# Two of the four weight block sums of each seven-product step on GpSimd instead of DVE

**Profile.** The page is one execution under the profiler, slowest core; times in us unless marked ns, Lnnn a source line. Parts: engine busy times, 40 slices in busy tenths (PEclk is TensorE's granted clock), DMA queues, the critical chain, the costliest instruction groups (busy, mean ns, idle before and its releaser), DMA issues.

```text
span 1562.2 us, 20733 instructions
## 1 busy us (share of the span) xinstructions
PE 1553.7 (99%) x7679; PEld 1312.3 (84%) x7679; DVE 1132.3 (72%) x1360; ACT 803.3 (51%) x958; POOL 33.7 (2%) x52
## 2 busy tenths in 40 slices
PE   9999999999999999999999999999999999999998
PEld 7878888888888888888888888888888888888887
DVE  5699867766676556655677777789867777787854
ACT  7355454444554544455455555544545555555643
POOL 5000110000000000000000000000000000000000
PEclk9999999999999999999999999999999999999999
DMA  8666665666655666666666666656666656666664
GB/s 264 205 175 189 199 174 167 196 184 187 200 183 173 198 201 196 183 183 178 188 186 194 174 183 204 197 180 211 208 186 187 197 166 200 196 193 190 192 199 150
DMA packets 157481, 297.37 MB, mean 190 GB/s; under 512 B 9655, under 2 KB 14499, under 8 KB 157408
## 3 DMA queue, kind: packets, MB, share of 16 engines
q1 hardware_dynamic: 156896, 296.13, 62.5%
q0 software_dynamic: 480, 0.26, 0.1%
q10 hardware_dynamic: 32, 0.01, 0.0%
HBM read 294.27 MB, written 2.10 MB: 190 GB/s over the span
## 4 chain that ended last, share of the span: by engine, by line
PE 95%; DVE 2%; ACT 1%; issue 1%; DMA 0%; SPq 0%; ACTq 0%; DVEq 0%
PE psum L568 21%; PE psum L595 16%; PE psum L597 16%; PE psum L596 16%; PE psum L574 11%; PE psum L557 4%; PE psum L559 4%; PE psum L558 4%; DVE w_lo L1431 1%; PE psum L771 0%; PE psum L720 0%; ACT w_hi L1060 0%; DMA xtok<-in_x 0%; PE psum L695 0%; PE psum L686 0%
## 5 line engine op out<-in xcount | busy, mean ns | idle before, releaser
L1431 DVE TENSOR_TENSOR w_lo<-raw,w_hi 128x1024 fp32r<-128x1024 f32 x547 | 664.0, 1222 | 349.2 <-ACT w_hi L1060 348.0
L1060 ACT CAST w_hi<-raw 128x1024 fp32r<-128x1024 f32 x546 | 569.6, 1049 | 578.7 <-PE psum L597 346.1
L568 PE MATMUL psum<-h_both,w_hi 128*128 128x512 f32 x1408 | 336.4, 391 | 0.0
L595 PE MATMUL psum<-w_hi,h_both 128*128 128x512 f32 x844 | 332.1, 394 | 0.2 <-DVE h_both L1479 0.2
L597 PE MATMUL psum<-w_hi,h_both 128*128 128x512 f32 x844 | 328.7, 389 | 0.0
L596 PE MATMUL psum<-w_lo,h_both 128*128 128x512 f32 x844 | 328.6, 389 | 0.0
L568 PEld LDWEIGHTS psum<-h_both,w_hi 128*128 128x128 f32 x1408 | 258.7, 188 | 50.3 <-DVE rB L1812 0.3
L597 PEld LDWEIGHTS psum<-w_hi,h_both 128*128 128x128 f32 x844 | 158.4, 188 | 33.4
L574 PEld LDWEIGHTS psum<-h_both,w_lo 128*128 128x128 f32 x1408 | 180.6, 191 | 6.9
L595 PEld LDWEIGHTS psum<-w_hi,h_both 128*128 128x128 f32 x844 | 158.5, 188 | 33.1 <-DVE h_both L1479 0.6
L596 PEld LDWEIGHTS psum<-w_lo,h_both 128*128 128x128 f32 x844 | 158.6, 188 | 31.7
(11 more groups left out here) (325 smaller groups left out, 1313.7 us busy)
## 6 DMA issues: line engine op xcount, KB each, us to landing
raw<-in_w_up SPq DMA_DIRECT2D x176, 512.0 KB, 3.8
raw<-in_w_gate SPq DMA_DIRECT2D x96, 512.0 KB, 3.7
raw<-in_w_in SPq DMA_DIRECT2D x89, 512.0 KB, 3.7
raw<-in_w_down SPq DMA_DIRECT2D x88, 512.0 KB, 4.7
raw<-in_w_out SPq DMA_DIRECT2D x32, 512.0 KB, 3.9
raw<-in_w_ple_gate SPq DMA_DIRECT2D x32, 512.0 KB, 4.5
raw<-in_w_moba_out SPq DMA_DIRECT2D x16, 512.0 KB, 4.6
raw<-in_w_conv_out SPq DMA_DIRECT2D x8, 512.0 KB, 4.2
```

Of the source, the lines that this page charges most:

```text
L568: mm = nc.tensor.matmul(wide[part][:, j, :], w_hi[:, c % RING, w], h_both[:, kt + k, :, :].rearrange("p h s -> p (h s)"), start=first and ...
L595: nc.tensor.matmul(o, sh, w_hi[:, c % RING, w], start=first and k == 0, stop=False, skip_group_check=True)
L1060: A.copy(w_hi[:, c % RING, :], raw[:, c % RING, :]).then_inc(chunk_high, 1)
L1431: V.tensor_tensor(w_lo[:, c % RING, :], raw[:, c % RING, :], w_hi[:, c % RING, :].bitcast(F32), ALU.subtract).then_inc(chunk_split, 1)
```

**Starting point.**

- time, median of 3 (lowest to highest): 1564.25 us (1563.94 to 1564.97)
- the profiled execution: its own time, span: 1564.31 us, 1562.2 us
- TensorE matmul busy (PE): 1553.7 us, 99%
- TensorE weight load busy (PEld): 1312.3 us, 84%
- DVE busy: 1132.3 us, 72%
- ACT busy: 803.3 us, 51%
- GpSimd busy (POOL): 33.7 us, 2%
- share of PE in the chain that ended last: 95%
- the first `w_down` stage: about 1022 to 1122 us of the span

**Reference program.**

```python
x = x + merged @ w_out[i]
h = rms_norm(x, norm_ffn_g[i])
u = causal_dwconv(h @ w_up[i], ffn_conv_w[i])
u_g, u_v = jnp.split(u, 2, axis=-1)
x = x + (jax.nn.silu(u_g) * u_v) @ w_down[i]
g = jax.nn.sigmoid(rms_norm(x, norm_ple_g[i]) @ w_ple_gate[i])
x = x + g * (p[i] @ w_ple[i])
```

**Change tried.** The first sum (`b11 + b12`, to `t_sum[:, 0]`) and the third (`b12 + b22`, over `b12` in `raw`) are made by GpSimd, in the order of the steps. DVE waits for the first and makes the other two. ACT's cast of the second chunk waits for the sum in place; its cast of `t_sum` waits for DVE's last sum.

```diff
+    first_added, third_added = sem("first_added"), sem("third_added")
...
+    def seven_steps():
+        for st, kt0 in ((FIRST_DOWN, 0), (SECOND_DOWN, K1)):
+            for g in range(2):
+                for s in st.sevens[g]:
+                    c = st.c0 + g * st.size + 2 * s
+                    row, col = (kt0 + 2 * st.pair_of[g, s]) * P, 2 * g * W
+                    yield st.number(g, s), c, row, col
...
             rsqrt(2 + k, cols, first)
+            if k == 6:
+                for n_, c, row, col in seven_steps():
+                    b11, b12 = raw[:, c % RING, 0:W], raw[:, (c + 1) % RING, 0:W]
+                    for c_ in (c, c + 1):
+                        pool.wait_ge(chunk_landed[c_ % RING], 16 * (c_ // RING + 1))
+                    if n_:
+                        pool.wait_ge(t_high, n_)
+                        pool.wait_ge(t_split, n_)
+                    nc.gpsimd.tensor_tensor(t_sum[:, 0, :], b11, b12, ALU.add).then_inc(first_added, 1)
+                    nc.gpsimd.tensor_tensor(b12, b12, raw[:, (c + 1) % RING, W:2 * W], ALU.add).then_inc(third_added, 1)
...
             if side:
-                act.wait_ge(t_summed, n_ + 1)
+                act.wait_ge(third_added, n_ + 1)
             high(st.c0 + k)
             if side:
+                act.wait_ge(t_summed, n_ + 1)
                 if n_:
                     act.wait_ge(t_used, n_)
                 A.copy(t_hi[:], t_sum[:]).then_inc(t_high, 1)
...
             if not side:
-                b11, b21 = (raw[:, c % RING, h * W:(h + 1) * W] for h in range(2))
-                b12, b22 = (raw[:, (c + 1) % RING, h * W:(h + 1) * W] for h in range(2))
+                b21, b22 = (raw[:, (c + h) % RING, W:2 * W] for h in range(2))
                 dve.wait_ge(chunk_landed[c % RING], 16 * (c // RING + 1))
                 dve.wait_ge(chunk_landed[(c + 1) % RING], 16 * ((c + 1) // RING + 1))
                 if n_:
                     dve.wait_ge(t_high, n_)
                     dve.wait_ge(t_split, n_)
-                V.tensor_tensor(t_sum[:, 0, :], b11, b12, ALU.add).then_inc(t_step, 1)
-                V.tensor_tensor(b12, b12, b22, ALU.add)
-                t_steps[0] += 1
-                dve.wait_ge(t_step, t_steps[0])
+                dve.wait_ge(first_added, n_ + 1)
                 V.tensor_tensor(t_sum[:, 1, :], t_sum[:, 0, :], b22, ALU.add).then_inc(t_step, 1)
```

**After the run.** Change in run time: +0.34%.

The changed kernel takes 1570.03 us (median of 7, 1567.66 to 1572.73), the kernel before 1564.25 us (median of 7, 1563.44 to 1565.93). The ratio is 1.0034, 95% interval 1.0024 to 1.0044: slower, by this ratio, by 5.3 us, 3.8 to 6.9. The two medians lie 5.8 us apart. The profiled execution took 1570.03 us, its span is 1568.3 us.

A forecast was written before the change was run, and what follows sets the result against it. The prediction took TensorE to bound the kernel, busy 26.00 of 26.00 us. Gains of 0.5 to 1 us and losses of as much were to cancel, giving 1564.4 us, range 1562.8 to 1568.5.

The forecast's parts named there:

- at most 2 us are to be won: TensorE's weight loads: 1.2 us of waits for t_lo, plus a gap of about as much ahead of the first product step.
- The loop of splits and loads: DVE's seven-product steps: every 10.0 us, tied by the buffer ring; TensorE needs 10.19 us, so 0.2 us to spare.
- GpSimd's add: GpSimd's sums in seven-product steps: 1.2 us for 512 columns, estimated from a 0.29 us select and 0.41 us fill.
- DVE's last sum would be ready 2.7 us after the load has landed: Seven-product step: DVE's two adds done at 2.7 us (before 2.6), t_lo 0.1 to 0.2 us later, loop 10.2 us.
- The way to the other side: GpSimd and DVE adds slow each other, or GpSimd takes 2 us each: loop about 11 us, 1569 us; slower, chance 0.20.
- the likeliest case: Whole kernel: no measurable change, 1564.4 us; within 0.2%, chance 0.77.
- Gains at the first step of a half, losses at the later ones, which cancel: Seven-product steps: DVE gains up to 1.4 us lead at first; gains of 0.5 to 1 us and equal losses cancel.

**Why the prediction was wrong.**

The main cause of the 5.3 us, shown: a DVE add that runs beside a GpSimd add takes 1.66 us instead of 0.69, and the 0.97 us come to lie on a loop with 0.2 us to spare, at ten of the thirteen seven-product steps. With GpSimd's second add left out (the third sum not made) and all else of the change kept, the DVE add took 0.69 us, the loop 10.27 us instead of 11.42, and the kernel 1562.4 us, under the 1564.6 of the kernel before it. With two adds run on GpSimd whose result nobody uses, beside the kernel before with all four sums on DVE, these sums took 4.30 us instead of 2.62, and the kernel 1577.3 us.

- **TensorE bounds the kernel, and at most 2 us are to be won.** Right for the kernel before. The kernel without the third sum showed those 2 us. It does not stay so after the change: TensorE was busy 24.16 of 26.00 us in the middle of the stage where it had been busy throughout, at a granted clock of 1.00 in both.
- **The loop of splits and loads, 10.0 us, has 0.2 us to spare beside TensorE's 10.2.** Right, and it decided the outcome. Loops of 10.3, 10.5, 10.9 and 11.4 us (third sum left out; third alone on GpSimd; first alone; both) gave times of 0.9987, 1.0011, 1.0015 and 1.0034 of that before. The loop alone does not give the time: with two extra adds on DVE it was 11.25 us and the ratio 1.0107, because there the first step of each stage lost time as well.
- **GpSimd's add, estimated at 1.2 us from smaller operations.** Nearly right: 1.29 us.
- **DVE's last sum would be ready 2.7 us after the load has landed, 0.1 us later than before, so the loop would be 10.2 us and nothing would change.** This is the step that failed. It priced DVE's two adds at 0.69 us each as if it had SBUF to itself. In the trace the sum was ready 3.9 us after landing (3.8 from GpSimd's start). The difference is the one stretched add, 0.97 us, and 0.2 us of a longer GpSimd add and its hand-over. With DVE's adds held back until both of GpSimd's were through, so that none ran beside another, the last sum came only 0.28 us later than in the changed kernel (4.09 against 3.81 us from GpSimd's start) and the kernel took 1572.2 us: the overlap had been worth next to nothing.
- **The way to the other side: the two engines slow each other, loop 11 us, 1569 us.** This is what happened, with loops of 10.9 to 11.4 us and a time of 1570.0 us. It had been given a chance of 0.20 and was left out of the likeliest case, though the diff put GpSimd's second add beside DVE's by construction; no row of the kernel before had the two engines' adds beside each other. The Trainium skill, "SBUF — State Buffer", section "Who interferes with whom", says that a DVE instruction with two SBUF inputs contends with a GpSimd instruction that reads SBUF. The Trainium skill, "SBUF — State Buffer", section "SBUF: two separate sides", calls the port pair that the two share an exclusive lock, which the one that starts first holds for its whole instruction. The traces agree in direction and nearly in size: the DVE add begun inside GpSimd's ended 0.54 us behind it (0.69 would be all of its work), and a DVE add begun 0.10 us before GpSimd's kept its 0.69 us while GpSimd's took 1.73 instead of 1.29 (0.44 more, where DVE's add had 0.59 to go).
- **Gains at the first step of a half, losses at the later ones, which cancel.** The pattern was right, the sizes not. TensorE, against the kernel before and less the offset ahead of the stage, was 0.6 us early at the first seven-product step, then 2.3 us late at the fourth, 4.5 at the eighth and 5.0 at the last. With the third sum left out it was 0.6 us early at the first step as well and 1.6 us early at the last.

Left open: the changed kernel's times scatter over 5 us, those before over 2.5. No run was aimed at that; in the profiled execution 1.2 us of the difference arose in the first 100 us of the run.

**What to carry to other kernels.**

An idle engine is no free engine. With the third sum alone moved to GpSimd, DVE was spared one add of 0.69 us, and one of its others took 0.97 us longer because it met GpSimd's; its sums were ready 3.1 us after the first began, where they had been ready after 2.62. Before moving work, draw the loop that frees and refills the buffers, from landing to release to landing, and compare it with the bounding engine's time; a busy share of 99% says nothing of how near the next limit is, which was 0.2 us in 10 here. Where a plan puts adds of GpSimd and of DVE on SBUF data beside each other, price the second as if it came after the first, and only then count the gain.

**What the runs showed of the hardware that was not expected.**

- The interference is nearly complete. With DVE waiting for both of GpSimd's adds, the last sum was ready 4.09 us after GpSimd's start; with 1.1 us of overlap it was ready after 3.81.
- It works both ways, by order of start. GpSimd's add took 1.29 us alone, 1.73 us when a DVE add had just begun, and 2.10 and 2.27 us at the first step of the first stage's second half, where it ran beside two of DVE's splits, which took 3.45 us together instead of 2.35.
- A GpSimd add that read one constant tile for both inputs hindered DVE's add nearly as much (1.52 us instead of 0.68) as one that read two blocks of weights (1.66 us).
- A delay of 1.4 us on DVE at each of 13 steps cost 16.4 us (1581.0 against 1564.6), nearly all of 13 x 1.4 = 18 us, while the changed kernel, with a loop as long, lost 5.3 us. The loop's length tells the loss only behind the first step of a half; what the first steps gain or lose comes on top. At the first step of all, the kernel with extra adds on DVE was 1.4 us late and the changed kernel 0.6 us early.
